# Stepping the SSD output stage between the heads of the scan

## The chip, the cores and the metric

The kernel runs on all 8 NeuronCores of one Trainium2 chip, one launch, with no exchange between cores. Each core takes two prompt sequences of 256 tokens and one latent sequence of 1,024 tokens through one layer of a hybrid backbone. The metric is device time in microseconds (us) of the slowest core; lower is better.

## The reference

For every token the layer computes `x + 0.5*g1*SwiGLU(h)`, then `x + g2*mixer(h)`, a second half-step SwiGLU and a final RMSNorm. The mixer has 4 gated-linear-attention (GLA) heads and 16 Mamba-2 (SSD) heads in 2 groups. The change lies in the SSD part, which is, in both directions of time:

```python
# per head h, per chunk, forward and backward
y_intra = einsum(scores * decay * dt, x)              # within the chunk
y_inter = einsum('tn,pn->tp', C, state) * exp(cum)    # from the chunks before
y = y_f + flip(y_b) + xs * d_skip
y = rmsnorm(y * silu(z), ssd_norm_w)                  # z = h @ w_in[:, z columns]
out = concat([o, y]) @ w_out
```

## The kernel before

A small recorder (`Prog.record`) keeps one list of instructions for each engine, in the order in which the Python code issues them, and works out the semaphore waits from the 512-byte pages of SBUF and the 2 KB banks of PSUM that an instruction reads and writes. Nothing is reordered: each engine gets its instructions in program order. A helper records each operation, so the profile gives the helper's line: L138 is a matmul, L142 a transpose, L159 an activation on ScalarE, L162 a two-input operation (VectorE or GpSimd), L179 a scalar-tensor-tensor on VectorE, L184 a copy on ScalarE, L186 a copy on VectorE, L189 a memset, L192 a DMA.

`mixer_sg` runs twice, for the 512 prompt tokens (4 chunks of 128) and for the 1,024 latent tokens (8 chunks). Each time it does the GLA heads and then the loop `for g in range(2)` over the two groups of 8 SSD heads. So there are four group passes: two with 4 chunks, here called prompt groups, and two with 8 chunks, called sample groups. A group pass loads weights, projects, convolves and transposes, and then scans. The scan loop goes over units; a unit is one chunk and 4 of the 8 heads, so that a chunk has an even and an odd unit.

- `st_A(u)`: 18 matmuls that fill two of the four banks PSB[0..3] with the cumulated log decays of a unit. `st_A` of the next unit is issued ahead of `st_B` of this one.
- `st_B(u)`: for each of its 4 heads, two exponentials on ScalarE (from those banks to one of 4 buffers `T_expL`), two scalar-tensor-tensors on VectorE (to one of 4 buffers `T_scr`), and three matmuls of 64 columns into the chunk's bank `YIN1[c % 2]`. A head takes two of each kind, so ScalarE can be two heads ahead of VectorE, and VectorE two heads ahead of TensorE.
- `rec_step(i)`: the recurrence of the state. It is done with unit 1 of a prompt group, and with unit 3 of a sample group; multiplications for it run on GpSimd.
- `st_C(c)`: the output stage of a chunk. Two 512-column matmuls (`byf`, `byb`: C times the stored states) into the banks PSB[6], PSB[7] (`MISC`), each scaled on VectorE into `t1` and `T_t2`; their sum on GpSimd; `YIN1` added on VectorE; 8 matmuls of 512 columns for z (`bz`); tanh on ScalarE; two scalar-tensor-tensors on VectorE, the last of which writes `yzk`; its sum of squares on ScalarE.

`st_C` of the chunks 0 and 1 comes after unit 3, that of each later chunk after its odd unit. After the last one the next group begins: a memset of `padv` on GpSimd (its memory was that of the stored states and temporaries), then the DMAs of its weights from the same GpSimd queue, then matmuls. After the second group, the squares feed a normalisation and the output projection.

Of the kernel before, what the change touches and what calls it, by code (L numbers as in the profile page):

```python
# [6 lines left out]
F32 = mybir.dt.float32  # L7
BF16 = mybir.dt.bfloat16
AF = mybir.ActivationFunctionType
ALU = mybir.AluOpType  # L10
# [278 lines left out]
def build(stage=2, debug=False):  # L289
# [35 lines left out]
    with contextlib.ExitStack() as es:  # L325
        sb = es.enter_context(nc.sbuf_tensor("SB", [128, SB_BYTES // 4], F32))
        ps = es.enter_context(nc.psum_tensor("PS", [128, 4096], F32))
        P = Prog(nc, "SB", "PS")
# [193 lines left out]
        if stage >= 2:  # L522
# [9 lines left out]
            class Rot:  # L532
# [3 lines left out]
                def next(self):  # L536
                    x_ = self.items[self.i % len(self.items)]
                    self.i += 1
                    return x_
# [19 lines left out]
            MM = Bump(o_rstd[0], 20480)  # L559
# [38 lines left out]
            def mixer_sg(T0, NT, seqs, v, is2d):  # L598
# [339 lines left out]
                for g in range(2):  # L938
# [10 lines left out]
                    SM = MM.take(2 * 4 * NCK * 8, F32).rearrange("p (d k c h) -> p d k c h", d=2, k=4, c=NCK)  # L949
# [45 lines left out]
                    for c4 in range(NCK // 4):  # L995
                        bt = bank().bitcast(BF16)
                        for cc in range(4):
                            c = c4 * 4 + cc
# [9 lines left out]
                    T_t2 = MA.take(512, F32)  # L1008
# [4 lines left out]
                    T_scr = [MM.take(128, BF16, align=512) for _ in range(4)]  # L1013
                    T_xw = [MM.take(512, BF16) for _ in range(2)]
                    T_dsk = [MM.take(128, BF16, align=256) for _ in range(8)]
                    v3 = lambda a: a.rearrange("p (h q) -> p h q", h=8)
                    bc3 = lambda a: a.unsqueeze(2).to_broadcast([128, 8, 64])
                    n8 = NCK * 8
# [12 lines left out]
                    for c4 in range(NCK // 4):  # L1031
                        bk = bank()
                        for cc in range(4):
                            c = c4 * 4 + cc
# [21 lines left out]
                    def rec_step(i):  # L1056
                        for si, (cs, init, oidx) in enumerate(seqs):
                            for d in range(2):
                                c = cs[i] if d == 0 else cs[-1 - i]
                                S = Sst[si][d]  # L1060
                                P.copy(Sstore[d][:, c, :], S, eng="act")
                                if init != "zero" and i == len(cs) - 1:
                                    continue
                                xw = T_xw[rxc[0] % 2]
                                rxc[0] += 1
                                P.tt(v3(xw), v3(x_tok[:, c, :]), bc3(SM[:, d, 2, c, :]), ALU.mult, eng="pool")
                                bk = MISC.next()
                                P.mm(bk, B_tok[:, c, :], xw)
                                P.tt(v3(S), v3(S), bc3(SM[:, d, 3, c, :]), ALU.mult, eng="dve")
                                P.tt(S, S, bk, ALU.add)  # L1070

                    def rec_finish():
                        for si, (cs, init, oidx) in enumerate(seqs):
                            if oidx is not None:
                                for d in range(2):
                                    S = Sst[si][d]
                                    bk = MISC.next()
                                    for q in range(4):
                                        P.transpose(bk[:, q * 128:(q + 1) * 128], S[:, q * 128:(q + 1) * 128], identF)
                                    stg = T_junk.rearrange("p (q n) -> p q n", q=4)  # L1080
                                    P.copy(stg, bk.rearrange("p (q n) -> p q n", q=4))
                                    for q in range(4):
                                        P.dma("sp", nss_out[oidx, d, 8 * g + 2 * q:8 * g + 2 * q + 2].rearrange("h p n -> (h p) n"),
                                              stg[:, q, :], och)

                    BBR = Rot([PSB[0], PSB[1], PSB[2], PSB[3]])
                    YIN1 = [PSB[4], PSB[5]]
# [6 lines left out]
                    def st_A(u):  # L1094
                        c, half = u
                        for d in range(2):
                            c0 = d * 16 + 8 * g + 4 * half
                            bb = BBR.next()
                            bbs[(u, d)] = bb
                            P.mm(bb.rearrange("p (h t) -> p h t", h=4), identB, negm[d], start=True, stop=False)  # L1100
                            for h4 in range(4):
                                o_ = bb[:, h4 * 128:(h4 + 1) * 128]
                                P.mm(o_, dtah[:, c, c0 + h4:c0 + h4 + 1].to_broadcast([128, 128]), TRIb[d],
                                     start=False, stop=False)
                                P.mm(o_, dtal[:, c, c0 + h4:c0 + h4 + 1].to_broadcast([128, 128]), TRIb[d],
                                     start=False, stop=(h4 == 3))

                    def st_B(u):
                        c, half = u
                        yin = YIN1[c % 2]  # L1110
                        for h4 in range(4):
                            hh = half * 4 + h4
                            scs = []
                            for d in range(2):
                                c0 = d * 16 + 8 * g
                                bb = bbs[(u, d)]
                                eL = T_expL[rot[0] % 4]
                                sc_ = T_scr[rot[0] % 4]
                                rot[0] += 1
                                P.act(eL, bb[:, h4 * 128:(h4 + 1) * 128], AF.Exp, bias=SM[:, d, 0, c, hh:hh + 1])  # L1120
                                P.stt(sc_, eL, dt[:, c, c0 + hh:c0 + hh + 1], CB_all[:, c, :], ALU.mult, ALU.mult)
                                scs.append(sc_)
                            xh = x_tok[:, c, hh * 64:(hh + 1) * 64]
                            P.mm(yin[:, hh * 64:(hh + 1) * 64], scs[0], xh, start=True, stop=False)
                            P.mm(yin[:, hh * 64:(hh + 1) * 64], scs[1], xh, start=False, stop=False)
                            P.mm(yin[:, hh * 64:(hh + 1) * 64], T_dsk[hh], xh, start=False, stop=True)

                    def st_C(c):
                        par = c % 2
                        gc = slice(c * 128, (c + 1) * 128)  # L1130
                        t1 = T_t1[par]
                        byf = MISC.next()
                        P.mm(byf, CT[:, gc], Sstore[0][:, c, :])
                        P.tt(v3(t1), v3(byf), bc3(SM[:, 0, 1, c, :]), ALU.mult)
                        byb = MISC.next()
                        P.mm(byb, CT[:, gc], Sstore[1][:, c, :])
                        P.tt(v3(T_t2), v3(byb), bc3(SM[:, 1, 1, c, :]), ALU.mult)
                        P.tt(t1, t1, T_t2, ALU.add, eng="pool")
                        P.tt(t1, t1, YIN1[par], ALU.add)
                        bz = MISC.next()  # L1140
                        for k in range(8):
                            P.mm(bz, hT[:, k, T0 + c * 128:T0 + (c + 1) * 128], sZ[:, k, :], start=(k == 0), stop=(k == 7))
                        P.act(T_zs, bz, AF.Tanh, scale=0.5)
                        P.stt(T_zs, T_zs, 1.0, bz, ALU.add, ALU.mult)
                        P.stt(yzk[g][:, c, :], T_zs, 0.5, t1, ALU.mult, ALU.mult)
                        P.act(T_junk, yzk[g][:, c, :], AF.Square, accum_out=ssacc[:, g * NCK + c:g * NCK + c + 1])

                    st_A(units[0])
                    defer_c = []
                    for ui, u in enumerate(units):  # L1150
                        if ui + 1 < len(units):
                            st_A(units[ui + 1])
                        st_B(u)
                        spu = (nstep + 3) // 4
                        for i_ in range(ui * spu, min((ui + 1) * spu, nstep)):
                            rec_step(i_)
                            if i_ == nstep - 1:
                                rec_finish()
                        if u[1] == 1:
                            defer_c.append(u[0])  # L1160
                        if ui >= 3 and ui % 2 == 1:
                            for c_ in defer_c:
                                st_C(c_)
                            defer_c = []
                MA.off = MA_ssd
                MM.off = 0
                yT = MA.take(8 * NT, BF16).rearrange("p (j t) -> p j t", j=8)
# [17 lines left out]
            if FLAGS["sgp"]:  # L1185
                mixer_sg(0, 512, [([0, 1], "zero", 0), ([2, 3], "zero", 1)], 0, False)
            if FLAGS["sgs"]:
                mixer_sg(512, 1024, [(list(range(8)), "load", None)], 1, True)
# [87 lines left out]
```

How the kernel before makes its waits and increments, by code:

```python
        def run(name, eng):  # L207
            for op in self.ops[name]:
                for (kind, key, val) in op.deps:
                    if kind == "e":
                        eng.wait_ge(esem[key], sig[key][val])
                    else:
                        eng.wait_ge(key.sem, 16 * (val if key.serial else key.n))
                ins = op.fn(eng)
                if op.chan is not None:
                    ins.then_inc(op.chan.sem, 16)
                elif op.signal:
                    ins.then_inc(esem[name], 1)
            if name == "sp":
                for ch in chans:
                    if ch.n:
                        eng.wait_ge(ch.sem, 16 * ch.n)
```

## Time and profile before

| | |
|---|---|
| median of 2 runs | 2247.83 us (2244.97 to 2250.69) |
| profiled execution, its own time | 2250.74 us |
| span of its slowest core (first to last instruction) | 2249.2 us |
| spans of the other cores | 2228.6 to 2243.9 us |
| TensorE busy | 1654.0 us (74%) |
| VectorE busy | 882.2 us (39%) |
| ScalarE busy | 690.9 us (31%) |
| GpSimd busy | 236.9 us (11%) |
| mean granted TensorE clock, slowest core | 0.838 |

PE is TensorE's matmuls, PEld its weight loads, DVE VectorE, ACT ScalarE, POOL GpSimd. Shares of busy time are means over the whole layer; the two feed-forward parts fill TensorE, the mixer does not. A granted clock of 1 is TensorE's level of 2.4 GHz, 0.5 is 1.2 GHz; a value between them is a mean over a stretch that had both. An idle time in brackets is that of the engine before the instruction, with what ended it.

### The profile page before, as it was taken

The page shows a single profiled execution, that of the slowest core. Times are in us where ns is not written, and L with a number is a line of the kernel's source. Part 1 is how long each engine was busy: PE and PEld are TensorE (multiplying, and loading weights), DVE is VectorE, ACT ScalarE, POOL GpSimd, SP SyncE. Part 2 cuts the span into 40 slices and gives each one's busy share as a digit, 9 for nine tenths or more (in the row PEclk, how much of TensorE's full clock was granted, in tenths as well). Part 3 has the DMA queues.
Part 4 walks back from the last instruction along what each step waited for, and adds up shares of the span by engine and source line. Part 5 has one row for each costly group of instructions (what it writes and reads, how often), then busy time and mean ns, then how long its engine had stood idle before and what let it go on. Part 6 is the DMA issues. An engine that isn't in the chain of part 4 may idle for free.

```text
span 2249.2 us, 29224 instructions; the slowest of 8 cores (2228.6 to 2249.2 us)
## 1 busy us (share of the span) xinstructions
PE 1654.0 (74%) x8984; PEld 810.4 (36%) x8984; DVE 882.2 (39%) x1911; ACT 690.9 (31%) x1596; POOL 236.9 (11%) x222
## 2 busy tenths in 40 slices
PE   1469999986665656459577659665876569999994
PEld 1324444432332333225234323332334224444442
DVE  0132211123655444444574573654275542111114
ACT  0161111025443323213444342442343352111006
POOL 1001111101000202011000010302030100000000
PEclk9979999996766667679688779687958689999996
DMA  9807678615231303046102003002100522443412
GB/s 152 159 10 102 86 104 95 65 12 65 40 50 35 43 15 47 19 45 86 20 15 34 10 10 47 6 1 31 26 2 1 75 38 38 57 51 33 46 12 112
DMA packets 184766, 106.67 MB, mean 47 GB/s; under 512 B 77686, under 2 KB 179367, under 8 KB 184616
## 3 DMA queue, kind: packets, MB, share of 16 engines
q0 software_dynamic: 170368, 85.28, 31.4%
q1 hardware_dynamic: 14248, 19.53, 2.6%
q8 instruction: 77, 1.26, 0.2%
q14 instruction: 73, 0.60, 0.1%
HBM read 179.57 MB, written 10.49 MB: 85 GB/s over the span
## 4 chain that ended last, share of the span: by engine, by line
PE 59%; DVE 12%; DMA 9%; ACT 9%; issue 8%; POOL 2%; DVEq 0%; ACTq 0%; SPq 0%; POOLq 0%
PE PS L138 57%; ACT SB L159 7%; DVE SB L162 5%; DVE SB L179 5%; DMA SB<-w_in 3%; DMA SB<-w_mod 2%; PE PS L142 2%; DMA SB<-xin 2%; DMA nss<-SB 2%; ACT SB L184 1%; POOL SB L162 1%; DVE SB L186 1%; ACT L159 1%; DMA SB<-ss 1%; DMA y<-SB 1%
## 5 line engine op out<-in xcount | busy, mean ns | idle before, releaser
L138 PE MATMUL PS<-SB 128*128 128x512 bf16 (+6 forms) x8430 | 1574.3, 341 | 403.0 <-DVE SB L179 123.7
L138 PEld LDWEIGHTS PS<-SB 128*128 128x128 bf16 (+1 forms) x8430 | 747.2, 105 | 1219.7 <-issue 664.9
L159 ACT ACTIVATE SB<-PS 128x512 f32<-128x512 f32 (+4 forms) x456 | 220.5, 509 | 679.6 <-PE PS L138 593.6
L162 DVE TENSOR_TENSOR SB<-SB,PS 128x512 bf16<-128x512 f32 (+2 forms) x248 | 157.4, 636 | 409.7 <-PE PS L138 357.3
L179 DVE SCALAR_TENSOR_TENSOR SB<-PS,SB 128x512 f32<-128x512 f32 (+1 forms) x216 | 145.8, 689 | 313.9 <-PE PS L138 230.9
L159 ACT ACTIVATE SB<-SB 128x512 bf16<-128x512 f32 (+6 forms) x310 | 168.3, 594 | 326.2 <-DVE SB L179 146.6
L162 DVE TENSOR_TENSOR SB<-SB 128x256 bf16<-128x256 bf16 (+6 forms) x382 | 211.1, 587 | 103.8 <-ACT SB L159 96.8
L142 PE MATMUL PS<-SB 128*128 128x128 bf16 (+2 forms) x554 | 86.3, 315 | 182.6 <-DVE SB L162 83.5
L159 ACT ACTIVATE SB<-PS,SB 128x128 f32<-128x128 f32 (+1 forms) x420 | 130.0, 398 | 125.2 <-DVE SB L179 78.4
L179 DVE SCALAR_TENSOR_TENSOR SB<-SB 128x128 bf16<-128x128 f32 (+3 forms) x435 | 142.0, 387 | 58.8 <-PE PS L138 28.4
L142 PEld LDWEIGHTS PS<-SB 128*128 128x128 bf16 (+2 forms) x554 | 64.5, 150 | 209.3 <-issue 207.9
L162 POOL TENSOR_TENSOR SB<-SB 128x512 bf16<-128x512 bf16 (+1 forms) x68 | 86.9, 1293 | 500.2 <-DVE SB L162 302.8
L184 ACT COPY SB<-PS 128x512 bf16<-128x512 bf16 (+1 forms) x78 | 44.6, 590 | 198.4 <-PE PS L142 185.3
L192 POOL DMA_DIRECT2D SB<-ffn_w_in x44 | 38.5, 876 | 507.6 <-PE PS L138 400.6
L186 DVE COPY SB<-PS 128x512 f32<-128x512 f32 (+3 forms) x71 | 39.8, 564 | 132.7 <-PE PS L142 73.3
L171 DVE TENSOR_SCALAR SB<-SB 128x128 bf16<-128x128 bf16 (+2 forms) x180 | 40.5, 267 | 125.3 <-PE PS L138 116.1
L184 ACT CAST SB<-SB 128x256 bf16<-128x256 f32 (+1 forms) x144 | 63.4, 476 | 78.2 <-DVE SB L179 37.3
L192 POOL DMA_DIRECT2D SB<-w_in x52 | 45.8, 883 | 358.0 <-PE PS L138 203.7
L162 DVE TENSOR_TENSOR SB<-PS,SB 128x512 f32<-128x512 f32 (+2 forms) x92 | 50.2, 577 | 66.0 <-PE PS L138 65.5
L179 DVE SCALAR_TENSOR_TENSOR SB<-SB,PS 128x256 f32<-128x256 f32 (+1 forms) x112 | 53.5, 518 | 25.4 <-ACT SB L159 21.6
L186 DVE CAST SB<-PS 128x256 bf16<-128x256 f32 (+2 forms) x66 | 32.5, 492 | 63.6 <-PE PS L138 63.6
L159 ACT ACT_TABLE_LOAD x32 | 41.1, 1283 | 47.7 <-DVE SB L186 31.4
(18 smaller groups left out, 147.4 us busy)
## 6 DMA issues: line engine op xcount, KB each, us to landing
SB<-ffn_w_in POOLq DMA_DIRECT2D x44, 512.0 KB, 7.1
SB<-w_mod POOLq DMA_DIRECT2D x18, 1024.0 KB, 15.0
SB<-ffn_w_out POOLq DMA_DIRECT2D x16, 704.0 KB, 9.2
SB<-w_in POOLq DMA_DIRECT2D x16, 512.0 KB, 6.7
SB<-w_in POOLq DMA_DIRECT2D x8, 1024.0 KB, 11.7
SB<-xin SPq DMA_DIRECT2D x12, 512.0 KB, 8.4
SB<-w_in POOLq DMA_DIRECT2D x24, 256.0 KB, 6.5
y<-SB SPq DMA_DIRECT2D x12, 512.0 KB, 2.7
```

What stands on the lines that cost most here:

```text
L138: self.record("pe", lambda e: e.matmul(out, lhsT, rhs, start=start, stop=stop), [lhsT, rhs] + ([] if start else []), [out])
L142: self.record("pe", lambda e: e.transpose(out, in_, ident), [in_, ident], [out])
L159: self.record("act", lambda e: e.activation(out, in_, func, **kw), reads, writes)
L162: self.record(eng, lambda e: e.tensor_tensor(out, in0, in1, op), [in0, in1], [out])
L171: self.record(eng, lambda e: e.tensor_scalar(out, in0, s1, None, op0), reads, [out])
L179: self.record(eng, lambda e: e.scalar_tensor_tensor(out, in0, scalar, in1, op0, op1), reads, [out])
L184: self.record("act", lambda e: e.copy(out, in_), [in_], [out])
L186: self.record(eng, lambda e: e.tensor_copy(out, in_), [in_], [out])
L192: self.record(q, lambda e: e.dma_start(out=out, in_=in_), [in_], [out], chan=chan)
```

## The change

`st_C` becomes a generator in seven steps. At the place where it was called, its first step runs (a copy of `YIN1` to `t1` on ScalarE) and the rest is put on a list, `pend`. After each head of `st_B`, `step_pend` runs one step of the oldest entry; a finished entry is dropped and the next takes its turn. What is left after the last unit is run there. The addition of `YIN1` on VectorE is gone; `byb` is scaled into a new buffer `T_t3`; there are two additions on GpSimd where there was one.

```diff
+                    T_t3 = MM.take(512, F32)
...
                             P.mm(yin[:, hh * 64:(hh + 1) * 64], T_dsk[hh], xh, start=False, stop=True)
+                            step_pend()
 
                     def st_C(c):
...
+                        P.copy(t1, YIN1[par], eng="act")
+                        yield
                         byf = MISC.next()
                         P.mm(byf, CT[:, gc], Sstore[0][:, c, :])
-                        P.tt(v3(t1), v3(byf), bc3(SM[:, 0, 1, c, :]), ALU.mult)
                         byb = MISC.next()
                         P.mm(byb, CT[:, gc], Sstore[1][:, c, :])
-                        P.tt(v3(T_t2), v3(byb), bc3(SM[:, 1, 1, c, :]), ALU.mult)
-                        P.tt(t1, t1, T_t2, ALU.add, eng="pool")
-                        P.tt(t1, t1, YIN1[par], ALU.add)
+                        yield
+                        P.tt(v3(T_t2), v3(byf), bc3(SM[:, 0, 1, c, :]), ALU.mult)
+                        P.tt(v3(T_t3), v3(byb), bc3(SM[:, 1, 1, c, :]), ALU.mult)
+                        yield
                         bz = MISC.next()
                         for k in range(8):
                             P.mm(bz, hT[...], sZ[:, k, :], start=(k == 0), stop=(k == 7))
+                        P.tt(t1, t1, T_t2, ALU.add, eng="pool")
+                        P.tt(t1, t1, T_t3, ALU.add, eng="pool")
+                        yield
                         P.act(T_zs, bz, AF.Tanh, scale=0.5)
+                        yield
                         P.stt(T_zs, T_zs, 1.0, bz, ALU.add, ALU.mult)
+                        yield
                         P.stt(yzk[g][:, c, :], T_zs, 0.5, t1, ALU.mult, ALU.mult)
                         P.act(T_junk, yzk[g][:, c, :], AF.Square, accum_out=ssacc[...])
+                        yield
+
+                    pend = []
+
+                    def step_pend():
+                        if pend:
+                            try:
+                                next(pend[0])
+                            except StopIteration:
+                                pend.pop(0)
+                                step_pend()
...
                             for c_ in defer_c:
-                                st_C(c_)
+                                gen_ = st_C(c_)
+                                next(gen_)
+                                pend.append(gen_)
                             defer_c = []
+                    while pend:
+                        step_pend()
```

## Rows read from the trace of the kernel before

**Rows 1.** The page's chain of work that ended last, shares of the span.

```profile
PE 59%; DVE 12%; DMA 9%; ACT 9%; issue 8%; POOL 2%; DVEq 0%; ACTq 0%; SPq 0%; POOLq 0%
```

**Rows 2.** Windows: window, length, busy of PE, PEld, DVE, ACT, POOL, granted clock, DMA.

```profile
822.00:837.00 15.00, 10.60 (x70) 6.05 (x70) 7.91 (x21) 5.77 (x22) 1.26 (x1) 0.77 0.01 2
...
1458.00:1472.50 14.50, 9.34 (x37) 3.80 (x37) 6.55 (x10) 3.12 (x7) 2.52 (x2) 0.73 0.00 0
...
1500.40:1514.40 14.00, 9.06 (x70) 5.64 (x70) 7.92 (x21) 5.65 (x22) 1.26 (x1) 0.88 0.01 2
```

**Rows 3.** Timeline, one chunk: start, duration, instructions, idle before and releaser.

```profile
1500.42 2.70 ACT L159 ACTIVATE SB<-PS,SB 128x128 f32<-128x128 f32 x10
1500.88 1.77 DVE L179 SCALAR_TENSOR_TENSOR SB<-SB 128x128 bf16<-128x128 f32 x6 [1.18 <-ACT SB L159]
...
1503.41 3.42 PE L138 MATMUL PS<-SB 128*128 128x64 bf16 x27 [0.39 <-DVE SB L179]
...
1506.67 1.14 DVE L179 SCALAR_TENSOR_TENSOR SB<-SB 128x128 bf16<-128x128 f32 x4 [2.10 <-PE PS L138]
...
1508.50 1.29 DVE L162 TENSOR_TENSOR SB<-PS,SB 128x512 f32<-128x512 f32 x2 [0.69 <-PE PS L138]
...
1509.34 3.21 PE L138 MATMUL PS<-SB 128*128 128x512 bf16 x26 [0.73 <-DVE SB L162]
1509.93 1.26 POOL L162 TENSOR_TENSOR SB<-SB 128x512 f32<-128x512 f32 x1 [12.63 <-DVE SB L162]
...
1511.32 0.60 ACT L159 ACTIVATE SB<-PS 128x512 f32<-128x512 f32 x1 [6.28 <-PE PS L138]
...
1512.97 0.69 DVE L179 SCALAR_TENSOR_TENSOR SB<-SB 128x512 bf16<-128x512 f32 x1 [0.18 <-DVE SB L179]
1513.75 0.63 ACT L159 ACTIVATE SB<-SB 128x512 f32<-128x512 bf16 x1 [1.83 <-DVE SB L179]
...
1514.38 4.28 ACT L159 ACTIVATE SB<-PS,SB 128x128 f32<-128x128 f32 x16
```

**Rows 4.** Timeline, the first two output stages of a sample group.

```profile
1457.85 0.68 DVE L162 TENSOR_TENSOR SB<-PS,SB 128x512 f32<-128x512 f32 x1
1458.02 0.62 ACT L184 CAST SB<-SB 128x512 bf16<-128x512 f32 x1 [0.84 <-DVE SB L162]
...
1472.55 3.22 ACT L159 ACTIVATE SB<-PS,SB 128x128 f32<-128x128 f32 x12
```

**Rows 5.** Timeline, the end of that group and the start of the next.

```profile
1548.53 3.19 PE L138 MATMUL PS<-SB 128*128 128x512 bf16 x8 [0.52 <-DVE SB L162]
...
1550.33 6.04 POOL L189 MEMSET SB<- 128x7128 bf16 x1
...
1554.72 0.19 ACT L159 ACTIVATION_READ_ACCUMULATOR SB<-SB 128x1 f32 x1
...
1569.15 3.15 PE L138 MATMUL PS<-SB 128*128 128x512 bf16 x7 [17.43 <-DMA SB<-w_in]
```

**Rows 6.** Timeline, prompt group: first output stage, memset, last accumulator read.

```profile
809.22 1.29 DVE L162 TENSOR_TENSOR SB<-PS,SB 128x512 f32<-128x512 f32 x2 [0.69 <-PE PS L138]
...
845.72 2.68 POOL L189 MEMSET SB<- 128x3096 bf16 x1
...
850.48 0.19 ACT L159 ACTIVATION_READ_ACCUMULATOR SB<-SB 128x1 f32 x1
```

**Rows 7.** Timeline, state recurrence: GpSimd beside VectorE; then GpSimd's minimum, median, maximum.

```profile
1438.94 5.41 POOL L162 TENSOR_TENSOR SB<-SB 128x512 bf16<-128x512 bf16 x4 [3.10 <-PE PS L138]
1439.51 1.02 DVE L162 TENSOR_TENSOR SB<-SB 128x512 f32<-128x512 f32 x1
...
1441.31 0.68 DVE L162 TENSOR_TENSOR SB<-SB 128x512 f32<-128x512 f32 x1
...
L162 POOL TENSOR_TENSOR SB<-SB x4: 1042/1494/1500, 1438.9 to 1442.9; 128x512 bf16<-128x512 bf16 x4
```

## Prediction

> **What bounds the kernel now.** The page's chain says that TensorE holds 59% of the span, the other compute engines 23% [rows 1]. That is a mean. In the four SSD scans the windows show no full engine: in a 14.00 us chunk TensorE is busy 9.06, VectorE 7.92, ScalarE 5.65 [rows 2]. So I read the timeline of one chunk, and found one chain, handed from engine to engine [rows 3]. Exponentials start at 1500.42, VectorE 0.46 later. VectorE's last four head operations of the chunk come at 1506.67, after 2.10 us idle, because a `T_scr` buffer is free only when TensorE, in its order, has done `st_A`. Then `st_C`: scaled `byf` and `byb` at 1508.50, GpSimd's addition at 1509.93, tanh at 1511.32, the last product at 1512.97, the squares at 1513.75, and only then the next exponentials, at 1514.38. `st_C` holds 5.9 us of the cycle (1508.50 to 1514.38). The first two in a row held 14.7 us (1457.85 to 1472.55) [rows 4].
>
> A group ends in one of two ways. After a first group GpSimd's last addition ends at 1550.33, the memset follows, then the weights' DMA, and TensorE starts at 1569.15: what moves the addition moves all of that. After a second group the last squares decide; their place in the pattern is 1554.91 [rows 5]. For a prompt group the two ends are 845.72 and 850.67 [rows 6].
>
> **What the change removes and adds.** VectorE loses the addition of `YIN1`, 0.69 us in each of 24 chunks. ScalarE gains a copy, 0.6 by tanh's row. GpSimd goes from one 1.26 us addition to two [rows 3]. No DMA is added or moved except by the ends above. The recurrence is over before the first stepped `st_C`, so the two `MISC` banks are not contested. These sums decide little; the order does. In the new order ScalarE stands still at three places in a chunk: at the copy (it needs the last head's matmuls), at tanh (it needs `bz`), at the squares (they need the last product). Behind each, in its queue, wait the exponentials, and behind them VectorE and TensorE.
>
> **One new chunk by hand**, from the start of its copy, with e0 to e3 and o0 to o3 its heads. Exponentials come 0.27 apart (4.28/16), VectorE's head operations 0.28 (1.77/6 is 0.29), the second of them feeds TensorE about 0.4 later; the 512-column operations are 0.65 apart (1.29/2) [rows 3]. Eight `bz` matmuls last 1.7 at the full clock (from 1509.34 to tanh, 1.98, less some 0.25, my estimate, to hand over), 3.2 in the slow case [rows 3, 5]. `st_A` is about 2.5 at the slow clock (27 matmuls in 3.42, nine of them small) and 1.4 at the full one (26 in 3.21, less `bz`) [rows 3].
> Copy 0 to 0.6; exponentials of e0 0.6; VectorE e0 1.04. TensorE: `st_A` to 2.5, e0 to 2.95, `byf` 3.4, `byb` 3.8, e1 4.3. VectorE scales them 3.5 to 4.8, then e2 from 4.75. TensorE: e2 done 5.85, `bz` to 7.6. Tanh 7.85; exponentials of o0 8.4; VectorE o0 8.9, first product 9.45, o1 10.1, last product 10.65 to 11.35. Squares 11.45; exponentials of o2 12.1, VectorE o2 and o3 12.5 to 13.6; TensorE done 14.1, next copy at 14.2.
> That takes the first `st_A` slow, `bz` full, as the trace has it now: after the sparse heads the clock was low (27 matmuls in 3.42), then full again for `bz` [rows 3]. The same list with all at the full clock gives 13.2, with all slow 15.7. So the steady cycle is not shorter than today's 13.9 (1500.42 to 1514.38, 13.96): the waits are spread, not hidden. The two chunks that carry 8 steps come out at 16.6 (full 15.5, slow 19.6; tanh twice) and 15.2 (14.7, 16.7).
>
> **Where it gains** is the pair after unit 3. Two stores of the state on ScalarE from 1458.02, then two copies: the second starts at 1459.8, where the exponentials of unit 4 now come at 1472.55 and would come at 1460.4 [rows 4]. **Where it gives back**: chunks 2 to 7 used to be done in their own cycles, and seven stages now share six cycles, with chunk 7 drained at the end.
> Sample group: 1459.8 + 4 x 14.2 + 16.6 + 15.2 = 1548.4. Then the drain: `byf`, `byb`, two scalings and two additions of 1.26 end 4.3 later, the squares 6.3 later: 1552.7 against 1550.33 is +2.4, 1554.7 against 1554.91 is -0.2 [rows 5]. Prompt group: copies end the pair's wait at 809.7 (809.22 plus a copy), then 14.2 + 16.6 gives 840.5; addition 844.8 against 845.72 is -0.9, squares 846.8 against 850.67 is -3.9 [rows 6]. Sum of the four groups: -2.6. All at the full clock: -3.4, -6.0, -3.1, -6.4 = -19. All slow: +13, +11, +4, +1 = +29.
>
> **The port.** Today GpSimd's addition runs while VectorE waits for it [rows 3]. Now VectorE's e2 operations, two SBUF inputs each, come beside the two additions. The recurrence shows such a pair: the first multiplication on GpSimd ran 1438.94 to 1439.98; a VectorE operation on SBUF alone, started at 1439.51, took 1.02 and ended 0.55 after it, where it takes 0.68 undisturbed; the next ones on GpSimd took 1.49 instead of 1.04 [rows 7]. So VectorE waited until GpSimd was through. In my list the first addition runs 4.3 to 5.55, so e2, ready at 4.75, waits 0.8; if the second addition (1.26) comes between the two operations of e2, 2.0 in all. The rows show one hold, not two in turn. I take 1.0, nearer to what is shown, for 20 of the 24 chunks (the four drained ones have no heads beside them): +20; bounds +0 and +40.
> The Trainium skill, "SBUF — State Buffer", section "Who interferes with whom", says that such a VectorE instruction and a reading GpSimd instruction share one port, and the later one is fully blocked; the 0.34 us that the row shows more agree with it. By that rule applied to both additions the 2.0 would be right; that is the second rival.
>
> **Sum:** 2250.74 - 2.6 + 20 = 2268; the profiled execution is 2.9 above the median of the runs, so I say 2266.
>
> **Rivals.**
> (1) The clock decides for the better: TensorE's work is spread over the whole cycle instead of waiting out `st_C` twice, and the level stays full. -19 + 20: about 2250, and 2232 if the port costs nothing. For it: the granted clock rises from 0.73 to 0.88 where cycles are even [rows 2]. Against: heads of three small matmuls are as sparse as before.
> (2) The port in turns: each addition holds VectorE once. -2.6 + 40: about 2287. For it: both additions are ready together; against: the second must first see the first finished.
> (3) Slower, by the clock: `bz` alone between sparse heads runs at 1.2 GHz, as at the end of a group (8 in 3.19), and tanh, with all exponentials behind it, waits 1.5 longer in each chunk. +29 + 20: about 2299. It decides where the granted clock in the steady chunks falls from 0.88 towards 0.7; prompt chunks are at 0.77 today [rows 2].
> (4) The waits are really hidden, ScalarE runs ahead enough, and a cycle falls to TensorE's busy 9 to 10 us: 4 x 6 less in each sample group, about 8 in each prompt group, some 65 in all: 2185. Against: ScalarE's order, and only four `T_expL`.
> (5) The port costs nothing, clock as now: 2248.
>
> **Chances.** Forecast (middle clock, port 0.5 to 1.5) 0.40; (1) 0.16; (2) 0.16; (3) 0.10; (4) 0.05; (5) 0.13. Range 2236 to 2296: from the full clock with a small port cost to the slow clock's beginning. Faster by over 2% (below 2203) only in (4): 0.05. Slower by over 2% (above 2293): (3) and the end of (2): 0.12. Within 2%, about what a measurement of this kernel can tell from no change: 0.83.
>
> **What the new profile would show.** Copies of 0.6 us on ScalarE ending an idle time by TensorE; exponentials of unit 4 some 12 us earlier; steady cycles of 14 to 16, and in each a ScalarE idle before tanh released by TensorE and one before the squares released by VectorE. If VectorE's e2 operations show a maximum far over their 0.3, the port is right; if they stay there, it is wrong. I am wrong at the root if cycles are below 12 or the group's end comes over 10 us earlier.

## The result, and the profile after

The changed kernel takes 2263.95 us (median of 11 runs) against 2250.73 us for the kernel before (median of 10); the ratio is 1.0059, with a 95% interval of 1.0046 to 1.0072. It is slower by 13 us, 0.6%. Some medians here contain runs in which one die ran at a lower clock, so I go by the ratios, which leave those out. The profiled execution took 2260.02 us with a span of 2258.5 us, against 2250.74 us and 2249.2 us.

The page of the changed kernel, its chain of waits and one group of instructions; below them the same group on the page of before:

```profile
PE 59%; DVE 12%; ACT 9%; DMA 9%; issue 9%; POOL 1%; DVEq 1%; ACTq 0%; SPq 0%; POOLq 0%
...
L179 DVE SCALAR_TENSOR_TENSOR SB<-SB 128x128 bf16<-128x128 f32 (+3 forms) x435 | 177.4, 462 | 104.1 <-ACT SB L159 92.3
...
L179 DVE SCALAR_TENSOR_TENSOR SB<-SB 128x128 bf16<-128x128 f32 (+3 forms) x435 | 142.0, 387 | 58.8 <-PE PS L138 28.4
```

The chain [rows 1] has hardly moved. The group has: with the same count of 435, of which 384 are the head operations of VectorE, it rose from a mean of 387 ns to 462 ns, 35 us more busy time for the same work. A longer mean at the same count says that something holds the instructions while they run. The head operations alone, 3,072 of them on the 8 cores, show it without a mixture: before, they last 347 ns on average and none over 354; now 320 of them, two for each of the 20 chunks of a core that have heads beside them, last over 500 ns, up to 1352.

The timeline of one steady chunk on the slowest core, from one copy of `YIN1` to the next (start, duration, instruction, idle before it and its releaser). It answers to [rows 3]:

```profile
1521.84 0.58 ACT L184 COPY SB<-PS 128x512 f32<-128x512 f32 x1 [1.15 <-PE PS L138]
...
1522.94 1.14 DVE L179 SCALAR_TENSOR_TENSOR SB<-SB 128x128 bf16<-128x128 f32 x4 [1.65 <-ACT SB L159]
...
1524.96 1.29 DVE L162 TENSOR_TENSOR SB<-PS,SB 128x512 f32<-128x512 f32 x2 [0.89 <-PE PS L138]
...
1525.80 1.26 POOL L162 TENSOR_TENSOR SB<-SB 128x512 f32<-128x512 f32 x1 [13.18 <-DVE SB L162]
1526.17 2.84 DVE L179 SCALAR_TENSOR_TENSOR SB<-SB 128x128 bf16<-128x128 f32 x4
1527.26 1.33 POOL L162 TENSOR_TENSOR SB<-SB 128x512 f32<-128x512 f32 x1 [0.20 <-DVE SB L179]
...
1527.36 6.57 PE L138 MATMUL PS<-SB 128*128 128x64 bf16 x35 [1.91 <-DVE SB L179]
...
1531.39 0.60 ACT L159 ACTIVATE SB<-PS 128x512 f32<-128x512 f32 x1 [6.86 <-PE PS L138]
...
1532.49 0.61 DVE L179 SCALAR_TENSOR_TENSOR SB<-SB 128x128 bf16<-128x128 f32 x2 [3.48 <-ACT SB L159]
...
1534.92 0.63 ACT L159 ACTIVATE SB<-SB 128x512 f32<-128x512 bf16 x1 [1.90 <-DVE SB L179]
...
1536.07 1.20 DVE L179 SCALAR_TENSOR_TENSOR SB<-SB 128x128 bf16<-128x128 f32 x4 [1.24 <-ACT SB L159]
...
1537.82 0.58 ACT L184 COPY SB<-PS 128x512 f32<-128x512 f32 x1 [1.15 <-PE PS L138]
```

The cycle is 16.0 us (1521.84 to 1537.82), where it was 13.96. It is one of the longest: over the 8 cores and both sample groups the last three cycles, which carry six steps each, average 15.3 us (14.3 to 16.2), and the six cycles of before 13.9. Look at 1526.17: four head operations take 2.84 us, in the same chunk as four that take 1.14, at 1522.94. GpSimd's two additions stand beside the long ones. The other three idle times are ScalarE's stands: copy, then VectorE idle 1.65; tanh after 6.86 idle, then VectorE idle 3.48; squares, then 1.24.

The chain of waits in that place (start, duration, what) shows which of the four delayed TensorE:

```profile
1526.17 1.05 DVE SB L179
1527.22 0.14 issue
1527.36 0.21 PE PS L138
```

The first operation took 1.05 instead of 0.35; TensorE started 0.14 after it and went on to `bz`. The rest of the 2.84 fell on the operations of head e3 behind the second addition (longest 1.35), and nothing waited for those.

Windows of three of the cycles, then of `bz` in the last of them and of `bz` in e1_noadd, the run without the additions (columns as in [rows 2]; the granted clock is the third number from the end):

```profile
1474.10:1491.30 17.20, 12.48 (x81) 6.80 (x80) 10.65 (x22) 6.60 (x21) 5.19 (x4) 0.70 0.01 1
1491.30:1505.80 14.50, 9.24 (x76) 5.88 (x73) 9.92 (x22) 6.11 (x22) 2.60 (x2) 0.84 0.01 2
...
1521.80:1537.80 16.00, 11.58 (x71) 6.89 (x70) 8.72 (x20) 6.07 (x20) 2.59 (x2) 0.61 0.01 2
...
1527.70:1531.20 3.50, 3.50 (x12) 1.29 (x12) 1.30 (x2) 0.00 (x0) 0.90 (x1) 0.50 0.02 5
...
1523.30:1525.10 1.80, 1.80 (x13) 0.86 (x14) 0.32 (x2) 0.00 (x0) 0.00 (x0) 1.00 0.03 9
```

The first row is the second cycle of the group, the one with two tanh. The granted clock was 0.88 in the steady chunk of before and is 0.61 in the third: a mean of a stretch that lay mostly at the lower of the two levels (1.2 of 2.4 GHz is 0.5), with TensorE idle for 1.91 us before head e2's matmuls. `bz` ran wholly at the lower level there (0.50, about 3.5 us), and at the full one in e1_noadd (1.00, 1.8 us). This is the slowest core. Over all 8 cores, in the 50 us from 1475, the mean is 0.84 before, 0.77 after, 0.81 in e1_noadd.

The start and the end of the first sample group, to compare with [rows 4, 5]:

```profile
1457.48 0.62 ACT L184 CAST SB<-SB 128x512 bf16<-128x512 f32 x1 [0.85 <-DVE SB L162]
1458.01 1.07 ACT L184 COPY SB<-PS 128x512 f32<-128x512 f32 x2
1458.96 2.19 ACT L159 ACTIVATE SB<-PS,SB 128x128 f32<-128x128 f32 x8
```

```profile
1557.22 6.04 POOL L189 MEMSET SB<- 128x7128 bf16 x1
...
1560.95 0.19 ACT L159 ACTIVATION_READ_ACCUMULATOR SB<-SB 128x1 f32 x1
...
1574.14 1.44 PE L138 MATMUL PS<-SB 128*128 128x512 bf16 x3 [16.31 <-DMA SB<-w_in]
```

The exponentials of unit 4 come at 1458.96 and not at 1472.55; the memset that starts the next group comes at 1557.22 and not at 1550.33. The time gained at the pair was given back in six cycles, and more.

For the experiments I use one more number, the **length of the four group passes**: on each core the time from the last state store (sample) or the last copy of a state for output (prompt) to the last squares, averaged over the 8 cores and summed over the four groups. It leaves the rest of the layer out.

| kernel | ratio to before, 95% interval | four passes, us |
|---|---|---|
| before | 1 | 291.5 |
| changed | 1.0059 (1.0046 to 1.0072) | 305.6 |
| e1_noadd | 1.0000 (0.9989 to 1.0011) | 288.5 |
| e2_dveadd | 0.9998 (0.9987 to 1.0009) | 286.8 |
| e3_ops | 1.0005 (0.9994 to 1.0015) | 291.7 |
| e4_late | 1.0014 (1.0003 to 1.0024) | 293.2 |
| e5_late3 | 0.9953 (0.9934 to 0.9972) | 283.0 |
| e6_late3_dve | 0.9868 (0.9847 to 0.9888) | 257.2 |
| e7_deep | 1.0016 (1.0002 to 1.0030) | 282.4 |
| e8_memset | 0.9963 (0.9945 to 0.9981) | 287.8 |
| e9_deep512 | 0.9836 (0.9786 to 0.9886) | 247.4 |
| e10_pair | 0.9917 (0.9901 to 0.9932) | 266.6 |
| e11_pair_deep | 0.9875 (0.9859 to 0.9891) | 261.5 |

The passes grew by 14.1 us, the kernel by 13: the loss is in the scans. The passes are from one profiled execution each. For e7 they fell by 9 while the ratio did not, so small differences of the sums alone prove little. (The runs are called by their labels, e1_noadd or e1; a *head* e0 to e3 is one of the heads of the prediction's list.)

### The profile page after: what moved, and what is told of

Its sections match the earlier page's. It is cut to its first block, busy times and chain, and to the rows that moved or that the text cites. A ratio compares the mean times of both kernels' runs of the same rounds, so it can differ in the third digit from the quotient of the medians.

```text
span 2258.5 us, 29323 instructions; the slowest of 8 cores (2241.3 to 2258.5 us)
## 1 busy us (share of the span) xinstructions
PE 1645.5 (73%) x8984; PEld 807.5 (36%) x8984; DVE 898.6 (40%) x1887; ACT 702.4 (31%) x1620; POOL 268.5 (12%) x246
## 3 DMA queue, kind: packets, MB, share of 16 engines
q8 instruction: 77, 1.26, 0.2%
## 4 chain that ended last, share of the span: by engine, by line
PE 59%; DVE 12%; ACT 9%; DMA 9%; issue 9%; POOL 1%; DVEq 1%; ACTq 0%; SPq 0%; POOLq 0%
PE PS L138 56%; ACT SB L159 7%; DVE SB L179 5%; DVE SB L162 5%; DMA SB<-w_in 2%; DMA SB<-w_mod 2%; PE PS L142 2%; DMA nss<-SB 2%; DMA SB<-xin 2%; ACT SB L184 1%; DVE SB L186 1%; ACT L159 1%; DMA SB<-ss 1%; DMA y<-SB 1%; POOL SB L162 1%
## 5 line engine op out<-in xcount | busy, mean ns | idle before, releaser
L162 DVE TENSOR_TENSOR SB<-SB,PS 128x512 bf16<-128x512 f32 (+2 forms) x224 | 141.0, 630 | 374.1 <-PE PS L138 357.3
L179 DVE SCALAR_TENSOR_TENSOR SB<-SB 128x128 bf16<-128x128 f32 (+3 forms) x435 | 177.4, 462 | 104.1 <-ACT SB L159 92.3
L162 POOL TENSOR_TENSOR SB<-SB 128x512 f32<-128x512 f32 (+1 forms) x92 | 118.5, 1299 | 483.4 <-DVE SB L162 285.0
L184 ACT COPY SB<-PS 128x512 f32<-128x512 f32 (+1 forms) x102 | 58.3, 587 | 213.8 <-PE PS L142 183.9
## 6 DMA issues: line engine op xcount, KB each, us to landing
SB<-w_mod POOLq DMA_DIRECT2D x18, 1024.0 KB, 12.1
```

The source lines that it names most:

```text
L162: self.record(eng, lambda e: e.tensor_tensor(out, in0, in1, op), [in0, in1], [out])
L179: self.record(eng, lambda e: e.scalar_tensor_tensor(out, in0, scalar, in1, op0, op1), reads, [out])
L184: self.record("act", lambda e: e.copy(out, in_), [in_], [out])
```

## Experiments

The theory is that of the prediction, in two parts: the port (GpSimd's additions hold VectorE), and the order (ScalarE stands in front of the exponentials, so interleaving gains nothing). The rivals are the clock, and the added work itself.

**The additions away.** Edit, on the changed kernel:

```diff
-                        P.tt(t1, t1, T_t2, ALU.add, eng="pool")
-                        P.tt(t1, t1, T_t3, ALU.add, eng="pool")
```

> The changed kernel without its two GpSimd additions (t1 keeps only the copy of YIN1: the part of y from other chunks is left out); all else as changed. Port theory: the four VectorE operations that took 2.84 us beside the additions fall back to 1.14 us, 1.7 us less in each of 20 chunks, 34 us, and some 2.5 us less at the end of each first group: about 2225, a ratio of 0.988 to before. Clock theory (the time went to TensorE at its lower level): only the ends change, about 2258, and the granted clock of the steady chunks stays where it is. Work theory (the added copy and addition cost by themselves): the copy stays, the additions were on an engine with nothing to do: about 2258 too.

Ratio 1.0000: the whole loss goes, but 13 us and not 34. The timeline of a steady chunk on its slowest core:

```profile
1521.28 1.29 DVE L162 TENSOR_TENSOR SB<-PS,SB 128x512 f32<-128x512 f32 x2 [0.50 <-PE PS L138]
...
1522.49 1.13 DVE L179 SCALAR_TENSOR_TENSOR SB<-SB 128x128 bf16<-128x128 f32 x4
...
1522.98 3.62 PE L138 MATMUL PS<-SB 128*128 128x64 bf16 x32 [1.22 <-DVE SB L179]
...
1525.28 0.60 ACT L159 ACTIVATE SB<-PS 128x512 f32<-128x512 f32 x1 [3.76 <-PE PS L138]
```

The four operations are at 1.13, as the port theory has it. My 34 us counted the whole 1.7 us of each chunk. From the first scaling to TensorE's start it is 1.70 here (1521.28 to 1522.98) and 2.40 in the changed kernel (1524.96 to 1527.36), 0.70 more. The traces of all cores, 160 chunks with heads beside them, say how often: the 0.70 (0.85 in one chunk of a sample group) is there in 14 of a core's 20 chunks, and in the other six, chunks 1 and 3, where the steps stand otherwise, nothing; the mean is 0.48, some 10 us a core. The rest of what was lost came behind it: from that start to tanh, the stretch of `bz`, it is 3.44 us on average in the changed kernel and 3.06 here, some 8 us more. Most of that is TensorE's clock: the eight matmuls of `bz` stand back to back, and take 3.0 us on average in the changed kernel and 2.7 here (2.6 before), as in the two rows above. From the first scaling to tanh it is 5.90 against 5.06, 0.84 a chunk, 17 us in 20 chunks, and the passes differ by 17.1. So the hold costs twice: once by itself and once by the lower clock, which here came and went with it. The rest of VectorE's longer busy time fell where nothing waited behind it.

**The additions on VectorE.** Edit: `eng="pool"` removed from both, nothing left out.

> The changed kernel with both additions on VectorE in the same place (after the third head), nothing left out. Port theory: no GpSimd instruction is beside the scan any more, so the 1.7 us hold goes; the two additions, 0.65 us each, come before the operations of head e3, which nothing waits for while bz runs: 30 to 36 us below the changed kernel, 2228 to 2234, ratio 0.990 to 0.993. Work theory: VectorE gets 1.3 us more in each of 24 chunks, so 2264 to 2295. Clock theory: near 2264.

Ratio 0.9998, the same as without them. So 1.3 us more of VectorE's work in each chunk cost nothing measurable, and the work theory falls. Nothing is left out of the result here, so the gain of e1 did not come from skipped work either. Its size was again 13 us and not 30 to 36, for the same reason.

**Memsets in their place.** Edit:

```diff
-                        P.tt(t1, t1, T_t2, ALU.add, eng="pool")
-                        P.tt(t1, t1, T_t3, ALU.add, eng="pool")
+                        P.memset(T_t2, 0.0, eng="pool")
+                        P.memset(T_t3, 0.0, eng="pool")
```

> The changed kernel with its two GpSimd additions replaced in place by two memsets of the same two buffers (again the part of y from other chunks is left out). A memset keeps GpSimd at work at the same moments but reads nothing. If VectorE is held because two instructions read SBUF through what the engines share: the four operations stay at 1.14 us, ratio to before 0.998 to 1.002, as without the additions. If any GpSimd work holds VectorE: 2 us or more for the four operations, ratio 1.003 to 1.006.

A chunk on core 1:

```profile
1513.00 1.29 DVE L162 TENSOR_TENSOR SB<-PS,SB 128x512 f32<-128x512 f32 x2 [0.61 <-PE PS L138]
...
1513.81 1.12 POOL L189 MEMSET SB<- 128x512 f32 x2 [13.80 <-DVE SB L162]
1514.20 1.13 DVE L179 SCALAR_TENSOR_TENSOR SB<-SB 128x128 bf16<-128x128 f32 x4
...
1514.70 3.62 PE L138 MATMUL PS<-SB 128*128 128x64 bf16 x32 [1.28 <-DVE SB L179]
```

GpSimd is busy beside VectorE from 1513.81 for 1.12 us, and the four operations take 1.13; of the 3,072 head operations none lasts over 354 ns. So it isn't GpSimd's being busy that holds VectorE. It was the additions, which read two SBUF inputs, as the head operations do. The ratio, 0.9963, is below the range that I gave and below that of e1, while the passes are the same (287.8 and 288.5 us); what the kernel gained beyond e1 is not explained.

**The new operations in the old order.** Edit, at the call:

```diff
-                                next(gen_)
-                                pend.append(gen_)
+                                for _ in gen_:
+                                    pass
```

> The changed kernel's operations in the order of before: each output stage is run to its end where it is called, with the copy, the two GpSimd additions and no addition of YIN1 on VectorE. Order theory (what costs is where the steps stand): GpSimd adds while VectorE waits for tanh anyway, so a chunk costs 0 to 0.3 us more than before and each first group's end 1.3 us: 2251 to 2260, ratio 1.000 to 1.004. Work theory: the operations cost wherever they stand: 2264 or more, ratio 1.006 and up.

Ratio 1.0005, no difference from before. In its timeline (core 1) both additions lie between the scalings and the products, while VectorE waits for tanh (idle 2.31), so they hold nobody:

```profile
1500.33 1.26 POOL L162 TENSOR_TENSOR SB<-SB 128x512 f32<-128x512 f32 x1 [10.88 <-DVE SB L162]
...
1501.80 1.27 POOL L162 TENSOR_TENSOR SB<-SB 128x512 f32<-128x512 f32 x1 [0.20 <-POOL SB L162]
1502.32 0.60 ACT L159 ACTIVATE SB<-PS 128x512 f32<-128x512 f32 x1 [2.41 <-PE PS L138]
1503.10 0.69 DVE L179 SCALAR_TENSOR_TENSOR SB<-SB,PS 128x512 f32<-128x512 f32 x1 [2.31 <-ACT SB L159]
```

Together with e1 and e2 this separates the two parts of the change. The operations alone: 0. The interleaving alone, without the port: 0. Only both together cost 13 us.

**ScalarE's steps later.** In e4 tanh comes one head later, both products together, the squares two heads behind; chunk 0 is done whole after unit 3, so that each other chunk has its 8 steps in one pair of units. Edit:

```diff
                         yield
+                        yield
                         P.act(T_zs, bz, AF.Tanh, scale=0.5)
                         yield
                         P.stt(T_zs, T_zs, 1.0, bz, ALU.add, ALU.mult)
-                        yield
                         P.stt(yzk[g][:, c, :], T_zs, 0.5, t1, ALU.mult, ALU.mult)
+                        yield
+                        yield
                         P.act(T_junk, yzk[g][:, c, :], AF.Square, accum_out=...)
...
+                                if c_ == 0:
+                                    for _ in gen_:
+                                        pass
+                                    continue
                                 next(gen_)
                                 pend.append(gen_)
```

> The changed kernel with tanh one head later, both products together and the squares two heads behind them, so that ScalarE does not stand before tanh (3.3 us of idle VectorE) and before the squares (1.24 us); chunk 0 is done whole after unit 3, so that each later chunk has its 8 steps in one pair of units. The additions stay on GpSimd. Order theory: a cycle loses 1.5 to 2.2 us, six in a sample group and two in a prompt group, and the 17 us cycles go, against some 4 us for chunk 0 in each group: 2235 to 2255. If the waits only move (TensorE's order, bz ahead of the heads, sets the cycle): no change, 2260 to 2270. Clock theory: no change as well.

Ratio 1.0014, about 10 us below the changed kernel, within the order theory's range. VectorE's idle time after tanh is 2.44 and no longer 3.48, so the stand at tanh is shorter but not gone; a head's distance is not enough for `bz`. The edit moved tanh, the squares and chunk 0 at once; which of them gave the 10 us isn't shown. One of its chunks (core 1, as in the other traces from here on):

```profile
1506.72 0.60 ACT L159 ACTIVATE SB<-PS 128x512 f32<-128x512 f32 x1 [2.66 <-PE PS L138]
...
1507.82 0.61 DVE L179 SCALAR_TENSOR_TENSOR SB<-SB 128x128 bf16<-128x128 f32 x2 [2.44 <-ACT SB L159]
...
1510.06 0.63 ACT L159 ACTIVATE SB<-SB 128x512 f32<-128x512 bf16 x1 [1.17 <-DVE SB L179]
```

e5 has also the copy after the second head of the next chunk instead of between two chunks (`P.copy(t1, YIN1[par], eng="act")` moved to the step with the scalings, `next(gen_)` at the call dropped).

> As the kernel with late tanh and squares, and the copy of YIN1 on ScalarE after the second head of the next chunk instead of between two chunks; additions on GpSimd. Order theory: the last place where ScalarE stands with exponentials behind it (VectorE idle 1.6 us at each chunk's start) goes: 1 us or more in 16 cycles, ratio 0.990 to 0.996. TensorE-order theory (VectorE waits for T_scr buffers that TensorE frees behind st_A and bz): no change from 1.001.

Ratio 0.9953, within the order theory's range: another 14 us (0.6%) from moving one 0.6 us instruction.

e6 is e5 with both additions on VectorE.

> All three ScalarE steps late and both additions on VectorE. Port and order theory: the holds of e5 and the 1.7 us go together, another 13 us at least: ratio 0.983 to 0.991. TensorE-order theory: VectorE's time is not what sets the cycle any more, so at most the 13 us that the additions alone gave: 0.995 to 1.000.

Ratio 0.9868, faster than before by 1.3% (30 us). One cycle of it:

```profile
1504.92 0.60 ACT L184 COPY SB<-PS 128x512 f32<-128x512 f32 x1
...
1508.14 1.48 DVE L162 TENSOR_TENSOR SB<-SB 128x512 f32<-128x512 f32 x2
...
1510.41 0.60 ACT L159 ACTIVATE SB<-PS 128x512 f32<-128x512 f32 x1 [1.72 <-PE PS L138]
...
1511.86 0.61 DVE L179 SCALAR_TENSOR_TENSOR SB<-SB 128x128 bf16<-128x128 f32 x2 [1.19 <-ACT SB L159]
...
1513.97 0.63 ACT L159 ACTIVATE SB<-SB 128x512 f32<-128x512 bf16 x1 [1.03 <-DVE SB L179]
...
1515.19 1.14 DVE L179 SCALAR_TENSOR_TENSOR SB<-SB 128x128 bf16<-128x128 f32 x4 [0.26 <-PE PS L138]
```

The cycle is 10.7 us (the copy at 1504.92 comes again 10.7 us later, and the four operations at 1515.19 belong to the next chunk's). ScalarE's idle before tanh is 1.72, not 6.86, and the two VectorE additions, 1.48 us, stand where VectorE would have waited. Over the 8 cores the last three cycles of a sample group average 10.9 us. The port was worth 13 us in the changed order and 19 us (0.9953 to 0.9868) with ScalarE's steps late; the passes say 17 and 26.

**Deeper buffers.** Edit on e6: 6 `T_expL` and 8 `T_scr`; to find room, `T_scr` aligned to 256 bytes.

> As the last kernel, with 6 buffers T_expL instead of 4 and 8 T_scr instead of 4, so that VectorE can be four heads ahead of TensorE while it does st_A and bz. TensorE-order theory: this is what was missing, 1 to 2 us in each cycle, ratio 0.975 to 0.986. Order theory: no more than 3 us below the last kernel.

Ratio 1.0016: outside what either theory said, and worse than e6 by 33 us. The trace:

```profile
1512.39 3.57 DVE L179 SCALAR_TENSOR_TENSOR SB<-SB 128x512 bf16<-128x512 f32 x9 [0.18 <-DVE SB L179]
...
1517.90 0.80 DVE L179 SCALAR_TENSOR_TENSOR SB<-SB 128x128 bf16<-128x128 f32 x2
```

Two head operations last 0.80 us instead of 0.61. The nine that last 3.57 us are a 512-column product and eight head operations, which come by turns 0.45 and 0.27 apart, where in e6 they are all 0.26 apart. Two `T_scr` lay in one 512-byte page, and the recorder makes the second writer of a page wait for the first: 0.18 us for every second head operation. With a page for each (`align=512`, `T_t3` moved):

> The kernel with all three ScalarE steps late and both additions on VectorE, with 6 buffers T_expL and 8 T_scr again, but each T_scr in a 512-byte page of its own. In the first try two of them shared a page, and VectorE's head operations came 0.43 us apart instead of 0.28, since the recorder makes each wait for the one before it. Page theory: they are back at 0.28 and the kernel is at least as fast as with 4 buffers, ratio at most 0.987. If depth is what was missing: 1 us and more in a cycle, 0.975 to 0.982. If depth itself does harm: 0.99 and up.

Ratio 0.9836, and the passes are 10 us shorter than those of e6. The spacing is back to 0.26, the first of the five again a 512-column product:

```profile
1495.53 1.74 DVE L179 SCALAR_TENSOR_TENSOR SB<-SB 128x512 bf16<-128x512 f32 x5
...
1497.47 1.14 DVE L179 SCALAR_TENSOR_TENSOR SB<-SB 128x128 bf16<-128x128 f32 x4 [0.20 <-ACT SB L159]
```

So the page theory holds. Whether the depth brings something by itself this run doesn't settle: the interval reaches from 0.9786 to 0.9886 and takes in e6's 0.9868. The pair e10 and e11 below says more. The ratio of e9 is the lowest of the study.

**The pair.** e10 is e6 with chunk 0 stepped too, two steps after each head in units 4 and 5:

```diff
+                            if pend and 4 <= 2 * c + half <= 5:
+                                step_pend()
                             step_pend()
```

> The kernel with all three ScalarE steps late, additions on VectorE and 4 buffers of each kind, but chunk 0 is stepped too: in units 4 and 5 two steps are run after each head, so that chunks 0 and 1 are both done there. It tests the one place where my prediction had a gain, the pair after unit 3: a whole output stage in a row costs about 6 us there, and spread over heads less. Order theory: 2 to 5 us less in each of the four groups than with chunk 0 whole, ratio 0.978 to 0.984. If spreading gains nothing: 0.987.

Ratio 0.9917, outside both expectations and 11 us worse than e6. Spreading lost against doing chunk 0 whole. With two steps to a head, tanh is again one head behind `bz`:

```profile
1461.88 0.60 ACT L159 ACTIVATE SB<-PS 128x512 f32<-128x512 f32 x1 [5.86 <-PE PS L138]
...
1462.66 0.69 DVE L179 SCALAR_TENSOR_TENSOR SB<-SB,PS 128x512 f32<-128x512 f32 x1 [2.79 <-ACT SB L159]
```

ScalarE waits 5.86 us for it and VectorE 2.79, with the exponentials of the next head behind. e11 has both changes, those of e9 and e10:

> Both: two steps after each head in units 4 and 5, and 6 and 8 buffers with a page each. If the two gains are apart, they add: 0.966 to 0.980. If either has taken the other's room, no better than the better of the two.

Ratio 0.9875. Against e9 the loss of spreading shows in the passes (261.5 and 247.4 us); the intervals of the ratios overlap. Against e10 the only difference is the depth, with its pages: 0.9917 to 0.9875, 9 us, with intervals that lie apart. So the deeper buffers do gain, about 9 us in this order, and spreading gained nothing.

## Why the prediction was right

The forecast was 2266 us, from -2.6 us for the order and +20 for the port, 17 more than before; measured were 2264 us and +13. (The sum as written, 2268 less 2.9, is 2265, and of the rivals some are counted from 2250.74 and some from the median; no chance hangs on these 1 to 3 us.) By its steps:

- **The order gives nothing (-2.6).** Right. Without the port the ratio is 1.0000 and 0.9998, and the passes of e1 are 3.0 us shorter than those of before.
- **The gain at the pair.** Right: the exponentials of unit 4 come 13.6 us earlier in their traces, where I had 12.1. The changed trace is 0.5 us ahead at the state stores.
- **The cycles.** I had 14.2 to 16.6 us without the port: 14.2 for the first and the last three, 16.6 and 15.2 for the two between. Over the 8 cores and both sample groups of e1 they average 14.9, 16.5, 15.3 and then 13.9 (13.1 to 15.2). With the port: 15.5, 17.8, 15.3 and then 15.3.
- **ScalarE's three stands.** They are in the timeline where I had them. Moving them later paid: e4, with tanh and squares (and chunk 0 whole), 10 us; e5, with the copy, 14 us more. The one at tanh was only shortened. Both changes together were 7% of the changed kernel's passes (305.6 to 283.0 us), which was not in the prediction, since it did not ask what another order would give.
- **The port.** The mechanism was right, the size not. I took 1.0 us a chunk, from bounds of 0 and 2.0; the hold itself costs 0.70 in 14 of 20 chunks, a mean of 0.48, some 10 us and not 20. The second rival (each addition holds VectorE once) is right about VectorE, which was held twice, 1.7 us, and wrong about the time: the second hold fell on head e3, not between the operations of head e2.
- **The clock.** I took it as before, 0.88 in a steady chunk, and put its cost at nothing. That was wrong: it fell to a mean of 0.77 over the cores, and rival 3's mechanism, `bz` at the lower level with tanh waiting behind it, is there in part of the chunks, 0.50 in the one shown. Between TensorE's start and tanh a chunk grew by 0.38 us on average, most of it the clock's, some 8 us in all. With the hold that makes the 17 of the passes. So the number came out by luck in part: a hold put too high and a clock put too low nearly cancel.
- **Hidden waits (rival 4).** Wrong for this change, but e6 reaches a cycle of 10.7 us with four `T_expL`: the room was there, and the order of ScalarE's steps and the port kept it shut.

## What to carry to other kernels

When work is woven into a loop step by step, look at each in-order engine's list: an instruction that waits for another engine stops everything behind it, so place it at least as many steps after its producer as that producer takes, and not one step behind. Count a moved operation also for what it will run beside; two engines that never overlapped before can now hold each other. And cost a hold by the instruction that is on the path, not by the sum of the busy time that it adds. Then look at what TensorE's granted clock did behind it; here that cost nearly as much again.

## What the runs showed of the hardware

- A GpSimd addition that reads SBUF and a VectorE operation with two SBUF inputs exclude each other: 1.05 and 1.35 us instead of 0.35, with additions of 1.26. The section "Who interferes with whom" of "SBUF — State Buffer" in the Trainium skill says so, and that a GpSimd instruction that only writes does not take part; the memset beside operations at 1.13 agrees.
- Who comes next after a hold was not shown by the rows of before. Here VectorE's next operation, already in its queue, passed ahead of GpSimd's second addition, which had to see the first finished (0.20 idle before it).
- In part of the chunks TensorE's granted clock was low with the hold and full without it: the same `bz` took about 3.5 us at a granted clock of 0.50 in the changed kernel and 1.8 at 1.00 in e1, after TensorE had been idle for 1.91 and 1.22 us.
- Writing two tiles to one 512-byte page of this kernel's recorder costs 0.18 us for every second VectorE head operation (it starts 0.45 us after the first and not 0.27), by a wait on the engine's own last instruction.
